# Products of zeros in TensorE's waits around the three routers of a three-layer network

**Profiler page.** One profiled execution on the slowest core, in us unless ns is written; L12 is line 12 of the kernel. 1 busy time (PEld: TensorE's weight loads), 2 busy tenths in 40 slices (PEclk: granted clock), 3 DMA queues, 4 the chain that ended last, 5 costly groups with the idle time before them and its releaser, 6 DMA issues.

```text
span 1820.2 us, 28662 instructions
## 1 busy us (share of the span) xinstructions
PE 1663.1 (91%) x11756; PEld 881.2 (48%) x11757; DVE 545.4 (30%) x1264; ACT 253.5 (14%) x541; POOL 37.8 (2%) x70
## 2 busy tenths in 40 slices
PE   6878998886779989999999999799889999999996
PEld 4457755553458644443434343585443443434342
DVE  5896223210117752111111111423432111111113
ACT  2102301000021411110011010122210100111010
POOL 7100000000000000000000000000000000000000
PEclk9889998998899989999999999899989999999998
DMA  6222347999994037999999999632259999999993
GB/s 234 93 93 93 127 185 294 421 421 421 421 425 190 23 119 306 427 428 428 428 429 430 427 429 428 266 139 93 75 224 424 428 428 428 429 428 428 429 428 162
DMA packets 51504, 570.18 MB, mean 313 GB/s; under 512 B 5744, under 2 KB 9200, under 8 KB 11248
## 3 DMA queue, kind: packets, MB, share of 16 engines
q1 hardware_dynamic: 47504, 561.12, 73.7%
q10 hardware_dynamic: 3936, 8.16, 1.3%
HBM read 568.21 MB, written 1.05 MB: 313 GB/s over the span
## 4 chain that ended last, share of the span: by engine, by line
PE 68%; DMA 18%; DVE 9%; issue 2%; POOL 1%; ACT 1%; SPq 1%; DVEq 0%; ACTq 0%; POOLq 0%
PE psum L856 24%; DMA ring<-in_e_up 17%; PE psum L888 10%; PE psum L786 6%; PE psum L665 6%; PE psum L900 5%; PE psum L673 3%; PE psum L1188 2%; PE psum L727 2%; PE psum L1144 2%; PE psum L1104 1%; PE psum L707 1%; DVE arena L1972 1%; PE psum L694 1%; PE psum L717 1%
## 5 line engine op out<-in xcount | busy, mean ns | idle before, releaser
L856 PE MATMUL psum<-ring,arena 128*32 128x512 f32 (+2 forms) x5120 | 521.2, 565 | 41.3 <-DMA ring<-in_e_up 31.9
L856 PEld LDWEIGHTS psum<-ring,arena 128*32 128x32 f32 x5120 | 171.5, 114 | 386.0 <-issue 374.6
L888 PE MATMUL psum<-ring,arena 128*32 128x512 f32 (+1 forms) x2304 | 257.1, 597 | 5.8 <-DMA ring<-in_e_down 5.8
L1784 DVE TENSOR_TENSOR arena<-arena,psum 128x512 f32<-128x512 f32 (+1 forms) x40 | 25.3, 634 | 578.4 <-PE psum L856 578.4
L665 PE MATMUL psum<-xT,ring 128*128 128x256 f32 x640 | 146.2, 390 | 6.1 <-DVE xT L1514 2.9
L888 PEld LDWEIGHTS psum<-ring,arena 128*32 128x32 f32 x2304 | 71.9, 110 | 161.7 <-issue 161.7
L900 PE MATMUL psum<-arena 128*128 128x512 f32 x320 | 148.0, 605 | 0.0
L786 PEld LDWEIGHTS psum<-arena,x_sb 128*128 128x128 f32 x1088 | 131.0, 197 | 31.5 <-issue 31.5
L786 PE MATMUL psum<-arena,x_sb 128*128 128x128 f32 x1088 | 140.1, 284 | 4.5 <-DVE arena L1744 4.5
L665 PEld LDWEIGHTS psum<-xT,ring 128*128 128x128 f32 x640 | 125.0, 197 | 26.5 <-issue 8.8
L900 PEld LDWEIGHTS psum<-arena 128*128 128x128 f32 x320 | 57.5, 189 | 90.9 <-issue 90.9
(11 more groups left out here) (324 smaller groups left out, 1323.7 us busy)
## 6 DMA issues: line engine op xcount, KB each, us to landing
ring<-in_e_up SPq DMA_DIRECT2D x64, 2048.0 KB, 17.2
ring<-in_e_down SPq DMA_DIRECT2D x64, 2048.0 KB, 15.6
ring<-in_e_gate SPq DMA_DIRECT2D x64, 2048.0 KB, 14.3
ring<-in_stream SPq DMA_DIRECT2D x26, 2048.0 KB, 13.4
ring<-in_e_gate SPq DMA_DIRECT2D x32, 1024.0 KB, 18.0
ring<-in_e_up SPq DMA_DIRECT2D x32, 1024.0 KB, 19.1
ring<-in_e_down SPq DMA_DIRECT2D x32, 1024.0 KB, 20.6
rows<-in_rows ACTq DMA_DIRECT2D x9, 512.0 KB, 5.3
```

The lines of the kernel that those rows point to most:

```text
L856: last = mm(psum[r, 5 + g, 0:FW], xg[:, u, k, r], w, start=(k == 0), stop=(k == KD - 1))
L888: last = mm(psum[r, (4, 7)[half], :], hT[:, f, r], w, start=(f == 0), stop=(f == F - 1))
```

**Timings so far.**

- median of 3 runs: 1825.1 us (1823.35 to 1825.74)
- the profiled execution: own time, span: 1822.05 us, 1820.2 us
- TensorE (PE) busy: 1663.1 us, 91% of the span
- VectorE (DVE) busy: 545.4 us, 30%
- mean granted TensorE clock: 0.951 of full speed
- chain that ended last: PE 68%, DMA 18%, DVE 9%
- weights read, mean rate: 568.21 MB, 313 GB/s
- rate in the expert stages of layers 2 and 3: about 428 GB/s
- routers 1, 2, 3: the first gather of 32 products (L786): 5.71, 6.44, 5.64 us
- routers 1, 2, 3: second 16 products of L760: 3.60, 3.60, 3.60 us
- routers 1, 2, 3: idle before the later transposes (L653): 1.75, 2.97, 2.18 us

**Reference program.**

```python
g_sel = argmax(x @ w_rg + b_rg)                 # 1 of 4 groups of experts
e_idx = top_k(softmax((x @ w_re + b_re)[g_sel]), 2)   # 2 of its 8 experts
y = sum over experts e of combine[:, e] * ((silu(x @ w_gate[e]) * (x @ w_up[e])) @ w_down[e])
# layer 1: x = x + y;   layers 2 and 3: x = layer_norm(alpha * x + y)
```

**Patch.** A helper waits for the zeros to have been written once (long before) and then issues `count` products of 128x128 by 128x512 zeros in bf16 into one PSUM bank, with nobody waiting for them. It is called in each router before and after the later transposes, before the count, and before the first gather, and once after the second layer's last expert step. In banks 0 and 1 the zeros are added to the sum that was just opened; in banks 4 and 7 they open a bank that the next real product opens again.

```diff
+    before_rank = {}
+
     def plan_moe(name):
...
         use((name + "count",), 6)
+        before_rank[name] = uses[7]
         use((name + "rank",), 7)
...
+        def idle_products(bank, count):
+
+            after(pe, "pool", "no_sum")
+            for _ in range(count):
+                mm(psum[:, bank, :], no_sum[:, 0:P], no_sum[:, :], start=(bank >= 4), stop=False, skip_group_check=True)
+
         def moe(e, tok):
...
             for th in range(TH):
                 if th:
+                    pe.wait_ge(bank_free[7], before_rank[e])
+                    idle_products(7, 8)
                     turn_to_T(e + "xT", tok, (None, None, e + "_tok1a", e + "_tok"), range(2, 4))
+                    idle_products(7, 3)
                 evacuated(pe, e + "xT", 2 * th)
                 evacuated(pe, e + "xT", 2 * th + 1)
...
             for b in range(4):
                 pe.wait_ge(bank_free[b], before_moe[e][b])
                 mm(psum[:, b, :], no_sum[:, 0:P], no_sum[:, :], start=True, stop=False, skip_group_check=True)
+            idle_products(0, 18)
 
             b = open_bank(pe, e + "count")
             after(pe, "vec", e + "_sel")
...
+            idle_products(1, 5 if e == "e1" else 14)
             after(pe, "vec", e + "_split")
             moe_wait(pe, e, "S", 1)
             gather(0, 0)
...
             moe_wait(pe, e, "scattered", STEPS[e])
             pe.sem_inc(flag("moe_sum_ready"), 1)
+            if e == "e2":
+                idle_products(4, 22)
```

**Estimate beforehand.** Router ends were taken as bound by an alternating TensorE-VectorE chain whose waits drop TensorE's clock to 0.50. Three routers 13 us, minus 1 for overhang, plus 1 behind the second expert stage: 13 us faster, 1812 us, range 1805 to 1820.

**Outcome.** New time over old: 0.9963, so close to no change.

| | before | after |
|---|---|---|
| median | 1825.1 us (1821.94 to 1825.74, 5 runs) | 1817.12 us (1815.05 to 1818.73, 5 runs) |
| the profiled execution: own time, span | 1822.05, 1820.2 us | 1818.73, 1816.8 us |
| mean granted TensorE clock | 0.951 | 0.966 |
| TensorE busy | 1663.1 us | 1678.4 us |

The change makes the kernel 8.0 us faster by the medians, ratio 0.9963 with a 95% interval of 0.9952 to 0.9973, so 5 to 9 us. TensorE is busy for 15 us more: the 142 products of zeros take 34.5 us in this trace, and the real products take some 19 us less.

What follows compares the result with a forecast made beforehand.

Steps and rivals of the forecast that it cites:

- The zeros keep the clock at full: TensorE's waits in the routers: zeros hold the granted clock at full, so second 16 router products take 1.95 us, not 3.60.
- A gain of 4 to 4.5 us by router: Router products, first gather, late transposes, count and rank: 4.5 us saved by router, counted as 4 in the first layer.
- the 13 of the forecast: All three routers together: 13 us gained, before the overhang and the zeros behind the second expert stage are counted.
- 14 zeros of 3.0 us in a wait of 2.24 us before the gather: Before the first gather: 14 zeros need 3.0 us in a wait of 2.24 that grows by the time rank saves.
- 1 us taken off for overhang: Zeros overrunning their waits in the routers: 1 us subtracted from the routers' 13 us.
- 1 us for the 22 zeros behind the second expert stage: After the second expert stage: zeros cover 4.7 us of a 9.8 us wait, clock most likely falls again; 1 us gained.
- The gain carries through the bandwidth-bound stages: Expert stages behind the routers: loads restart with TensorE's first step, so the router's gain of 4.5 us (first layer 4) carries through.

**Why the prediction was right, and where it counted too much.**

The main cause of the outcome, 1825.1 to 1817.12 us (ratio 0.9963), is TensorE's clock in the three routers. With the same 142 products cut to 4 columns, so the same instructions and next to no work, the kernel took 0.9998 of the time before; with 512 columns the second 16 router products of each router run at a granted clock of 1.00 instead of 0.50. In the trace the routers got 9.3 us shorter. The forecast was 1812 us with a range of 1805 to 1820: the direction and the mechanism were right, the gain was 8 us instead of 13.

**"The zeros keep the clock at full": right, with one exception.** The second 16 router products take 1.95 us instead of 3.60 in all three routers, the first gathers 3.73 instead of 5.71, 6.44 and 5.64, the late transposes 0.66 us per four. The exception is in the third router, where the clock fell inside the 14 zeros ahead of the gather (0.64 over 4.7 us, 1.00 over the first 0.86 us of them). The Trainium skill, in "TensorE: Matmul & The Clock Gate" (Part 1: The HAM clock gate), has a gate that passes half or all of a 2.4 GHz clock by how busy the array has lately been. The trace agrees: the second router products ran at 0.50 before, at 1.00 with full products in the waits, and at 0.50 again with thin ones; the operands of the full products were all zeros, which did not hinder it.

**A gain of 4 to 4.5 us by router: right where the overrun was all but gone.** With 8 zeros instead of 14 ahead of the gather, the three routers gave 4.3, 5.0 and 4.3 us in the trace, 13.6 together against the 13 of the forecast.

**14 zeros of 3.0 us in a wait of 2.24 us before the gather, and 1 us taken off for overhang: the step that failed.** The term was mis-sized. The wait was read as one, but TensorE first waits for VectorE to have read the rank's bank, and the zeros stand behind that wait: 1.33 us were over when they began, and 1.4 us were left until S, the selection matrices, was ready. The overrun was 1.4 us in the second router, where the 14 ran at full clock in 3.18 us, and 3.1 us in the third, where they took 4.87. Cutting the 14 to 8 shortened the two routers by 1.3 and 3.0 us. So the overhang was about 4.3 us instead of 1, and the routers gave 9.3 us in the trace instead of 13.6. Of these 4.3 us some 1.7 are owed to the clock in the third router and not to the count alone; the clock fell before an eighth zero was through, so it is not shown that 8 hold it where 14 do not, only that it held in both kernels that had 8.

**1 us for the 22 zeros behind the second expert stage: wrong, they gave nothing.** The clock fell in the 4.8 us behind them, as thought, and the transposes took 1.97 us as ever. The reason goes deeper: with 42 zeros instead of 22 the clock was 1.00 as long as they ran, 9.2 us of the wait, and still the way from the first transposes to the projections took 5.91 us, since VectorE's normalisation sets when the second transposes start and the clock fell between the two. Filling the first wait alone gained nothing there.

**The gain carries through the bandwidth-bound stages: right.** The expert stages take the same time from their first product on (225.68 and 225.40, 464.30 and 464.86 us), so each starts and ends earlier by what its router saved.

**Not foreseen: a stall at a place that the change does not touch.** The forecast's sum has no term for it, and the range held all the same. The added instructions push everything behind them further down the stream. Where TensorE leaves the first expert stage it skips the loop for overflowing experts by a branch, and there it now sat idle for 4.52 us instead of 1.56. Moving the stream on by 186 more places with thin products at the very start brought 1.56 us back; moving the kernel before by 68 places gave it 4.95 us. The stall is thus owed to the place of the code. The traces also show what came in it. In all five kernels that stalled, a transfer of 16 KB on a DMA queue named "instruction" began 1.7 to 2.3 us after the last sum, and TensorE went on 1.7 to 1.8 us after its end; in the three that did not stall, none fell between the sum and the transposes. That this queue is TensorE's is an inference: it made 45 such transfers before the change, 46 in the kernels with 68 to 287 more instructions for TensorE, and 47 in those with 327 to 473 more. The Trainium skill, in "Runtime: NRT & Kernel Launch" (Instruction fetch mechanics), has instructions fetched in blocks in sequence, and a taken branch to one not yet there waits for it. The traces agree with that, as far as a transfer and a wait that come together can.

**What stays open** is the price of that stall. In the traces the passage from the first expert stage to the second router is 3.6 to 5.6 us longer where it stood, in part by a cold stretch behind it that came in the change but not in the shifted kernel before, and came without the stall in one run. In timed runs the shift cost the kernel before 0.07% (-0.02% to 0.16%), and removing it on top of the shorter zeros changed nothing that can be told (0.9940 and 0.9941). The span of the profiled execution fell by only 3.4 us where the medians fell by 8.0. The traced execution of the changed kernel was the slowest of its five (1818.73 us), that of the kernel before (1822.05 us) lay 3 us under its median, and the changed one had lost 1.2 us before the first router, where nothing was changed. Single executions of the changed kernel lie 3.7 us apart, so one pair of traces cannot split such sums.

**What to carry to other kernels.**

Products of zeros that keep TensorE's clock up are worth what the real products behind the wait would lose at half clock, as long as they end before the wait does: count from the moment at which the last wait ahead of them ends, not from the last real product, and rather too few than too many (here 8 instead of 14 before two gathers made the routers 4.3 us shorter in the trace; the medians differ by 2.6 us, with overlapping intervals). If another engine sets the start of the products behind the wait, and the clock falls again in a short wait between them, filling the long wait alone can give nothing, as behind the second expert stage here. A longer instruction stream can open a stall behind a branch elsewhere; a control with the same instructions and next to no work in them tells the two effects apart.

**What the runs showed of the hardware.**

- The same zeros after the same idle time of 1.33 or 1.34 us kept the clock in the second router (14 in 3.18 us) and lost it in the third (14 in 4.87 us, granted 0.64), in three kernels alike. In the third router it fell less than 1 us after the zeros had begun. Whether a gap costs the clock was not decided by its length alone.
- A weight-load-and-multiply pair of 4 columns costs about 28 ns (93 in 2.62 us); 142 of them spread over the waits changed the time by nothing that can be measured (0.9998, 0.9987 to 1.0009).
- Shifting TensorE's instructions by 68 places, with the work unchanged, turned a wait of 1.56 us behind a skipped block into 4.95 us. A transfer of 16 KB of instructions fell into the wait in each of the five kernels with the long one and in none of the three with the short one.
